# Sixteen experts' down-projection weights asked for by ScalarE on its own DMA queue instead of by SyncE

## The chip, the cores and the metric

The kernel runs on one core of one Trainium2 chip. A core has TensorE (PE) for matmuls, VectorE (DVE), ScalarE (ACT) and GpSimd (POOL) for everything else, and SyncE (SP), which here only issues transfers. Sixteen DMA engines carry all transfers of the core. The metric is the device time of one execution in microseconds (us).

## The reference, cut to what matters

The program is one block with a gated recurrence, a long convolution and a mixture of experts, followed by two layers with attention and dense feed-forward parts. The change touches the experts alone:

```python
h = rmsnorm(x, g_ffn[l])
aff = jax.nn.softmax((h @ w_router[l]).astype(f32), axis=-1)
vals, idx = lax.top_k(jnp.swapaxes(aff, 1, 2), cap)      # 16 experts, 32 tokens each
xe = h[bidx, idx]
gt = jnp.einsum('becd,edf->becf', xe, w_gate[l])         # 1024 -> 2048
up = jnp.einsum('becd,edf->becf', xe, w_up[l])           # 1024 -> 2048
ye = jnp.einsum('becf,efd->becd', jax.nn.silu(gt) * up, w_down[l])   # 2048 -> 1024
x = x + jnp.zeros_like(x).at[bidx, idx].add((ye * vals[..., None]).astype(dt))
```

Beside the experts the kernel also computes the keys and values of the later memory attention, `mem_n @ wkv`, one piece per expert.

## The kernel before, in words

Everything is fp32. Each expert needs three weight matrices of 8 MB, which are read from HBM in slots of 1 MB: 8 gate slots, 8 up slots and 8 down slots, `ESLOTS` = 24. A gate or up slot is 128 rows of 2048 numbers, 8 KB each; a down slot is 2 x 128 rows of 1024 numbers, 4 KB each. Slots land in a ring of `ERING` = 16 buffers (L434), so slot s takes the buffer of slot s - 16. Its down slots therefore take the buffers of the same expert's gate slots, the next expert's gate slots those of the up slots, and the next up slots those of the down slots. Each buffer has its own landing semaphore, `e_land`; TensorE counts the slots that it has consumed in `slots_done`.

SP issues all slots in the order in which they are consumed (L3035 to L3070): the first 16 ahead of the stage, then in a loop over pairs of experts it waits, for each slot, until the slot 16 places earlier is consumed, and issues. After the last gate slot of an expert it also waits until the memory projection of the expert before is made (`kv_made`) and issues one slot of `x_wkv` (`kv_slot`).

TensorE works an expert in this order (L977 to L1058): it gathers the 32 tokens (L996), multiplies gate slots 0 to 3, gathers the rest, multiplies the other gate slots and the 8 up slots (`wide`, L1006), turns the product `silu(gate) * up` (L1021), makes a memory projection (L1035), multiplies the down slots in four pairs (L1043) and adds the result to the tokens' sums (L1058). A slot or a pair is begun when it has landed.

ScalarE does for each expert (`expert`, L1828): the Silu of the gate product as soon as all 8 gate slots are consumed, a copy of the turned product (`actT`), which TensorE waits for before the memory projection, a copy of the projection, a copy of half the expert's result, and the issue of a 256 KB store of keys or values (`kv`, L1849) on its own DMA queue. An engine runs its instructions in order, and an issue that the queue does not accept yet holds everything behind it.

After the stage SP streams the slots of the first feed-forward layer through four of the same buffers (L3071).

Of the kernel before, what the change touches and what calls it, by code (L numbers as in the profile page):

```python
# [30 lines left out]
ERING = 16  # L31
ESLOTS = 24
PAIR = 2 * ESLOTS
EXPERTS, CAP, FE = 16, 32, 2048
# [323 lines left out]
def program(nc, A, out):  # L358
    ctx = ExitStack()
    with ctx:  # L360
# [11 lines left out]
        def S(name):  # L372
            if name not in sems:
                sems[name] = ctx.enter_context(nc.semaphore(name))
            return sems[name]
# [28 lines left out]
        def at(kib, *shape, parts=P):  # L404

            n = math.prod(shape)
            v = scr[0:parts, int(kib * 256):int(kib * 256) + n]
            assert kib * 256 + n <= SCR
            names = " ".join("abcd"[:len(shape)])
            return v if len(shape) == 1 else v.rearrange(  # L410
                f"p ({names}) -> p {names}", **{k: s for k, s in zip("abcd", shape)})
# [4 lines left out]
        def cst(name, n):  # L416
# [6 lines left out]
        plan, MOE, after = stream_plan()  # L423
# [10 lines left out]
        e_ring = [at(48 + 8 * i, SLOT) for i in range(6)] + [r[:, :] for r in ring] + [  # L434
            r[:, :] for r in (e_hi0, e_lo0, e_hi1, e_lo1)] + [hx[:, i * SLOT:(i + 1) * SLOT] for i in range(2)]
        assert len(e_ring) == ERING and PAIR % ERING == 0 and EXPERTS % 2 == 0 and MOE % RING == 0
        FREE = AFTER - ERING
        e_land = [S(f"expert_landed{i}") for i in range(ERING)]
        slots_done = S("slots_done")
# [25 lines left out]
        def paired(v):  # L465
            return v.rearrange("p (g c) -> p g c", g=2)
# [39 lines left out]
        def m2(bank):  # L506
            return bank[:, :].rearrange("p (m t) -> p m t", m=2)
# [1018 lines left out]
        def _(act):  # L1526
# [3 lines left out]
            def copy(o, i):  # L1530
                return act.activation(o, i, ACT.Copy)  # L1531
# [293 lines left out]
            act.activation(rmem, psd[1][:, 0:T], ACT.Sqrt, bias=eps_col, scale=1.0 / D).then_inc(S("mem_rooted"), 1)  # L1825
            act.drain().then_inc(S("kv_stage_free"), 16)

            def expert(pair, e, keys):  # L1828

                    first = MOE + e * ESLOTS  # L1830
                    act.wait_ge(slots_done, PAIR * pair + first + 8)
                    act.activation(sg_e, psd[0][:, :], ACT.Silu).then_inc(S("sg_e"), 1)  # L1832
                    act.wait_ge(S("turned"), 2 * pair + e + 1)
                    copy(actT[:, :, :], psd[0][:, :].rearrange("p (b n) -> p b n", b=4)).then_inc(S("actT"), 1)
                    act.wait_ge(S("kv_made"), 2 * pair + e + 1)
                    if keys:
                        act.activation(k_sq, m2(psd[0]), ACT.Square).then_inc(S("k_squared"), 1)
                    act.wait_ge(S("kv_stage_free"), 32 * pair + 16 * e + 16)
                    copy(kv_st, psd[0][:, :]).then_inc(S("kv_read"), 1)
                    act.wait_ge(slots_done, PAIR * pair + first + ESLOTS)  # L1840
                    copy(ye[:, 0, :], psd[2][:, :]).then_inc(S("ye_ready"), 1)
                    if keys:
                        act.wait_ge(S("k_summed"), 2 * pair + e + 1)
                        act.activation(k_rs, psd[1][:, 0:T], ACT.Sqrt, bias=eps_col,
                                       scale=1.0 / 256).then_inc(S("k_root"), 1)
                        act.wait_ge(S("k_scaled"), 2 * pair + e + 1)
                    else:
                        act.wait_ge(S("kv_read"), 2 * pair + e + 1)
                    act.dma_start(kv[e, bass.ds(pair, 1), :, :].rearrange("a p c -> (a p) c"),  # L1849
                                  kv_st).then_inc(S("kv_stage_free"), 16)  # L1850
# [1157 lines left out]
        @block.sync  # L3008
        def _(sp):
            def slot(n, src, words=SLOT):  # L3010

                if n >= RING:
                    sp.wait_ge(lo_cut, 2 * (n - RING + 1))
                sp.dma_start(ring[n % RING][:, 0:words], src).then_inc(land[n % RING], 16)

            sp.dma_start(x[:, :, :], A["xT"].rearrange("(k p) t -> p k t", p=P)).then_inc(S("x_in"), 16)
            sp.dma_start(con[:, :], A["consts"]).then_inc(S("con_in"), 16)
            sp.dma_start(par[:, :], A["params"]).then_inc(S("par_in"), 16)
            for n, (_, _, name, i) in enumerate(plan):
                slot(n, A[name][i])  # L3020

            def expert_slot(s, pair):

                e8, t = 16 * pair + 8 * (s // ESLOTS), s % ESLOTS
                dst = e_ring[s % ERING]
                if t < 16:
                    src = A["w_gate" if t < 8 else "w_up"][bass.ds(e8 + t % 8, 1), :, :]
                    src = src.rearrange("a p c -> (a p) c")
                else:
                    src = A["w_down"][bass.ds(e8 + t - 16, 1), :, :, :].rearrange("a i p c -> p (a i) c")  # L3030
                    dst = dst.rearrange("p (i c) -> p i c", i=2)
                sp.dma_start(dst, src).then_inc(e_land[s % ERING], 16)  # L3032


            for s in range(ERING):  # L3035
                if s == ERING_SCR:
                    sp.wait_ge(S("z_cut"), 4)
                elif s == ERING_SCR + 5:
                    sp.wait_ge(S("merged"), 4)
                elif ERING_RING <= s < ERING_RING + RING:  # L3040
                    sp.wait_ge(lo_cut, 2 * (MOE - RING + s - ERING_RING + 1))
                elif s == ERING_CUT:
                    sp.wait_ge(slots_done, MOE - 1)
                elif s == ERING_CUT + 2:
                    sp.wait_ge(slots_done, MOE)
                expert_slot(s, 0)

            def kv_slot(l, j):

                sp.dma_start(kv_w, A["x_wkv"][l, bass.ds(j, 1), :, :].rearrange("a p c -> (a p) c")).then_inc(  # L3050
                    S("kv_w_landed"), 16)

            XB.was_read(sp, ("token_sq",))
            kv_slot(0, 0)
            with sp.Fori(0, EXPERTS // 2 - 1) as pair:
                for s in range(ERING, PAIR + ERING):
                    sp.wait_ge(slots_done, PAIR * pair + (MOE + s - ERING + 1))
                    expert_slot(s, pair)
                    if s == 16 + ERING - 1:
                        sp.wait_ge(S("kv_made"), 2 * pair + 1)  # L3060
                        kv_slot(1, pair)
                    if s == ESLOTS + 16 + ERING - 1:
                        sp.wait_ge(S("kv_made"), 2 * pair + 2)
                        kv_slot(0, pair + 1)
            for s in range(ERING, PAIR):
                sp.wait_ge(slots_done, PAIR * (EXPERTS // 2 - 1) + MOE + s - ERING + 1)
                expert_slot(s, EXPERTS // 2 - 1)
                if s == 16 + ERING - 1:
                    sp.wait_ge(S("kv_made"), EXPERTS - 1)
                    kv_slot(1, EXPERTS // 2 - 1)  # L3070
            for m, (_, _, name, (l, i, *kh)) in enumerate(after):  # L3071
                n = AFTER + m
                if m < RING:
                    sp.wait_ge(slots_done, FREE + ERING_RING + m + 1)
                else:
                    sp.wait_ge(lo_cut, 2 * (dense_at[n - RING] + 1))
                src, dst = A[name][l, i], ring[n % RING][:, :]
                if n in paired_slots:
                    tiles = (i, i + FSTEPS + 1, FSTEPS) if kh else (2 * (i // 2), 2 * (i // 2) + 2, 1)
                    part = kh[0] if kh else 1 - i % 2 if name == "mix_out" else i % 2  # L3080
                    src = A[name][l, tiles[0]:tiles[1]:tiles[2], :, part * 1024:(part + 1) * 1024].rearrange("g p c -> p g c")
                    dst = paired(dst)
                elif name.endswith("_wo") and name.startswith("ffn"):
                    src = src.rearrange("i p c -> p i c")
                    dst = dst.rearrange("p (i c) -> p i c", i=2)
                elif name == "mix_in" and i == 10:
                    src, dst = src[:, 0:KD * P], dst[:, 0:KD * P]
                sp.dma_start(dst, src).then_inc(land[n % RING], 16)
            for i in range(4):
                XB.was_read(sp, ("seam", "final", i))  # L3090
                sp.dma_start(turned_to(out.rearrange("(k p) t -> p k t", p=P), i), turned_to(sq, i)).then_inc(S("out_stored"), 16)
            sp.wait_ge(S("out_stored"), 64)
# [84 lines left out]
```

## Time and profile before

| | us |
|---|---|
| runs of the kernel before | 2630.36, 2626.06, 2630.59 (median 2630.36) |
| profiled execution | 2633.14 |
| its span, first to last instruction | 2631.4 |
| expert stage, first down issue to last down pair | 396 to 1357 |
| TensorE busy, whole span | 2312.9 (88%) |
| mean HBM rate, whole span | 254 GB/s |

The profile shows one execution. An instruction has a start, a duration and, where its engine stood idle before it, what ended the idle time. `SPq` and `ACTq` are the issue of a transfer on SP's and ACT's queue; its duration is the time until the queue has accepted it. The time to landing counts from the start of the issue to the last byte. In the tables of DMA queues, q1 is SP's, q10 ACT's and q0 GpSimd's. A packet is one row of a transfer, and small packets signal its completion.

### The profile page before, as it was taken

Reading aid. Unit: us, or ns where it says so; the run is one execution under the profiler, and the core shown is the slowest. Engines: PE = TensorE matmul, PEld = TensorE weight load, DVE = VectorE, ACT = ScalarE, POOL = GpSimd, SP = SyncE. Lnnn points to the kernel's source line nnn. Section 1 sums busy time; section 2 is a strip of 40 time slices with the busy share of each in tenths; the row PEclk is TensorE's granted clock in tenths of the full one; section 3 lists DMA queues with packets and bytes.
Section 4 is the critical chain, followed back from the end, with each engine's and each line's share of the span. In section 5 each row is a group of like instructions: output and inputs, shape, how many; then the busy total and the mean of one; then the engine's idle time right before and its main releaser. Section 6 shows DMA issues by size and latency. Waiting matters only on the chain.

```text
span 2631.4 us, 37287 instructions
## 1 busy us (share of the span) xinstructions
PE 2312.9 (88%) x15288; PEld 1646.0 (63%) x15288; DVE 1069.1 (41%) x1681; ACT 857.0 (33%) x1348; POOL 77.1 (3%) x87
## 2 busy tenths in 40 slices
PE   7998998777777777777679999899999999899999
PEld 7996593233322232232248888788888889778887
DVE  7767760000000000000025566565456457565544
ACT  4483140000010000000034455355445445544543
POOL 0000012000000000000000001000000000200000
PEclk9999999888898888888879999999999999898999
DMA  6434089999999999999986552144556554033553
GB/s 241 175 133 145 2 335 403 424 425 425 425 425 425 425 424 425 425 425 426 425 340 219 188 176 105 39 156 144 191 182 211 186 184 158 26 113 101 188 188 116
DMA packets 133202, 669.15 MB, mean 254 GB/s; under 512 B 10826, under 2 KB 14069, under 8 KB 89168
## 3 DMA queue, kind: packets, MB, share of 16 engines
q1 hardware_dynamic: 127760, 650.14, 63.8%
q0 software_dynamic: 3008, 12.96, 1.4%
q10 hardware_dynamic: 2304, 4.20, 0.4%
q8 instruction: 96, 1.57, 0.2%
q14 instruction: 34, 0.28, 0.0%
HBM read 662.01 MB, written 5.24 MB: 254 GB/s over the span
## 4 chain that ended last, share of the span: by engine, by line
PE 59%; DMA 22%; SPq 6%; DVE 5%; issue 3%; ACT 2%; DVEq 2%; POOLq 1%; ACTq 0%; POOL 0%
PE psd L641 22%; PE psd L635 10%; PE psx L641 9%; DMA ring<-in_w_up 8%; SPq L3032 6%; DMA ring<-in_w_down 5%; DMA hx<-in_w_down 3%; PE psd L1006 2%; DMA hx<-in_w_up 2%; DMA ring<-in_w_gate 2%; PE psx L1058 2%; PE psd L1043 1%; DVE scr L2082 1%; PE psd L996 1%; PE psx L1299 1%
## 5 line engine op out<-in xcount | busy, mean ns | idle before, releaser
L2082 DVE TENSOR_TENSOR w_lo<-ring,w_hi 128x1024 fp32r<-128x1024 f32 x436 | 515.9, 1221 | 392.7 <-ACT w_hi L1542 391.8
L1542 ACT ACTIVATE w_hi<-ring 128x1024 fp32r<-128x1024 f32 x436 | 437.0, 1048 | 474.2 <-PE psd L641 248.7
L641 PE MATMUL psd<-w_hi,h_cut 128*128 128x512 f32 x1536 | 481.7, 395 | 3.5 <-DVE h_cut L2082 3.5
L635 PE MATMUL psd<-h_cut,w_hi 128*128 128x256 f32 x1824 | 336.6, 287 | 11.7 <-DVE h_cut L2082 7.5
L641 PEld LDWEIGHTS psd<-w_hi,h_cut 128*128 128x128 f32 x1536 | 284.4, 189 | 60.7 <-DVE h_cut L2082 4.4
L641 PE MATMUL psd<-w_lo,h_cut 128*128 128x512 f32 x768 | 300.5, 391 | 0.0
L635 PEld LDWEIGHTS psd<-h_cut,w_hi 128*128 128x128 f32 x1824 | 287.7, 194 | 16.6 <-issue 13.9
L635 PE MATMUL psd<-h_cut,w_lo 128*128 128x256 f32 x912 | 260.1, 285 | 0.0
L641 PE MATMUL psx<-w_hi,halves 128*128 128x512 f32 x704 | 218.2, 391 | 0.0
L1531 ACT ACTIVATE scr<-psd 128x512 f32<-128x512 f32 x48 | 28.6, 596 | 573.4 <-PE psd L1021 357.0
L2082 DVE TENSOR_TENSOR scr<-psd,scr 128x512 f32<-128x512 f32 x20 | 13.8, 691 | 430.6 <-PE psd L1006 430.5
L1006 PE MATMUL psd<-scr 128*32 128x512 f32 x768 | 127.4, 773 | 63.7 <-DMA scr<-in_w_up 56.1
L635 PEld LDWEIGHTS psd<-h_cut,w_lo 128*128 128x128 f32 x912 | 176.9, 194 | 0.0
L641 PEld LDWEIGHTS psd<-w_lo,h_cut 128*128 128x128 f32 x768 | 144.7, 188 | 30.9
L641 PEld LDWEIGHTS psx<-w_hi,halves 128*128 128x128 f32 x704 | 131.3, 188 | 26.6
L1006 PE MATMUL psd<-ring,scr 128*32 128x512 f32 x512 | 85.7, 766 | 60.3 <-DMA ring<-in_w_up 42.7
L641 PE MATMUL psx<-w_lo,halves 128*128 128x512 f32 x352 | 137.2, 390 | 0.0
L2579 DVE COPY scr<-psd 128x512 f32<-128x512 f32 x16 | 11.1, 692 | 291.7 <-PE psd L1043 291.7
L1531 ACT ACTIVATE scr<-psx 128x192 f32<-128x192 f32 (+3 forms) x141 | 59.8, 433 | 179.5 <-PE psx L885 64.2
L1006 PEld LDWEIGHTS psd<-scr 128*32 128x32 f32 x768 | 20.2, 121 | 152.3 <-DMA scr<-in_w_up 122.9
L1006 PEld LDWEIGHTS psd<-ring,scr 128*32 128x32 f32 x512 | 12.5, 119 | 123.3 <-DMA ring<-in_w_up 85.5
L1832 ACT ACTIVATE scr<-psd 128x512 f32<-128x512 f32 x16 | 9.6, 597 | 229.5 <-PE psd L1006 229.5
(391 smaller groups left out, 2912.9 us busy)
## 6 DMA issues: line engine op xcount, KB each, us to landing
ring<-in_ffn_wi SPq DMA_DIRECT2D x88, 1024.0 KB, 5.3
scr<-in_w_gate SPq DMA_DIRECT2D x48, 1024.0 KB, 19.9
scr<-in_w_down SPq DMA_DIRECT2D x48, 1024.0 KB, 22.6
scr<-in_w_up SPq DMA_DIRECT2D x48, 1024.0 KB, 26.8
ring<-in_ffn_wo SPq DMA_DIRECT2D x44, 1024.0 KB, 4.9
ring<-in_w_gate SPq DMA_DIRECT2D x32, 1024.0 KB, 19.0
ring<-in_w_up SPq DMA_DIRECT2D x32, 1024.0 KB, 26.7
ring<-in_w_down SPq DMA_DIRECT2D x32, 1024.0 KB, 22.9
```

The source lines that it names most:

```text
L635: mm = pe.matmul(o, w[u], a[:, v, :], start=start and i == 0, stop=stop and i == 2, **kw)
L641: mm = pe.matmul(o, a[:, u, :], w[v], start=start and i == 0, stop=stop and i == 2)
L996: mm = pe.matmul(psd[1][:, k * CAP:(k + 1) * CAP], h_tok[:, tt, k * P:(k + 1) * P], onehot[:, tt, bass.ds(2 * pair + e, 1), :].rearrange(" ...
L1006: mm = pe.matmul(psd[t // 8][32 * j:32 * j + 32, :], xs[:, t % 8, :], e_ring[s % ERING][:, j * 512:(j + 1) * 512], start=(t % 8 == 0), sto ...
L1043: mm = pe.matmul(psd[2 + half][32 * j:32 * j + 32, :], actT[:, kt_ % 4, 32 * (kt_ // 4):32 * (kt_ // 4) + 32], down_rows(n)[:, j % 2, half ...
L1058: pe.matmul(acc[b][:, :], PT[:, tt * P:(tt + 1) * P], ye[:, half, :], start=False, stop=False, skip_group_check=True).then_inc(S("moe_sum" ...
L1299: mm = pe.matmul(tri(b, n)[r, q, :], MATS[lhs][p][r, q, :], rhs(p, q)[r, :], start=True, stop=True)
L1531: return act.activation(o, i, ACT.Copy)
L1542: act.activation(hi, src, ACT.Copy).then_inc(hi_cut, 1)
L2082: return dve.tensor_tensor(o, a, b, op)
L2579: dve.tensor_copy(ye[:, 1, :], psd[3][:, :]).then_inc(S("ye_ready"), 1)
L3032: sp.dma_start(dst, src).then_inc(e_land[s % ERING], 16)
```

## The change: the down slots move from SP's order to ACT's

ACT gets a function `down_slot`, and issues the eight down slots of an expert right behind the Silu of that expert. ACT's wait for the Silu, that eight gate slots are consumed, is also what frees the eight buffers. SP's loops skip the down slots (`t` from 16 to 23); its gate, up and memory slots stay in their order and keep their waits. TensorE's and DVE's instructions stay the same.

```diff
+            def down_slot(pair, e, t):
+
+                at = (e * ESLOTS + 16 + t) % ERING
+                act.dma_start(e_ring[at].rearrange("p (i c) -> p i c", i=2),
+                              A["w_down"][bass.ds(16 * pair + 8 * e + t, 1), :, :, :].rearrange("a i p c -> p (a i) c")
+                              ).then_inc(e_land[at], 16)
+
             def expert(pair, e, keys):
 
                     first = MOE + e * ESLOTS
                     act.wait_ge(slots_done, PAIR * pair + first + 8)
                     act.activation(sg_e, psd[0][:, :], ACT.Silu).then_inc(S("sg_e"), 1)
+                    for t in range(8):
+                        down_slot(pair, e, t)
                     act.wait_ge(S("turned"), 2 * pair + e + 1)
...
                 for s in range(ERING, PAIR + ERING):
-                    sp.wait_ge(slots_done, PAIR * pair + (MOE + s - ERING + 1))
-                    expert_slot(s, pair)
+                    if s % ESLOTS < 16:
+                        sp.wait_ge(slots_done, PAIR * pair + (MOE + s - ERING + 1))
+                        expert_slot(s, pair)
                     if s == 16 + ERING - 1:
                         sp.wait_ge(S("kv_made"), 2 * pair + 1)
                         kv_slot(1, pair)
```

On ACT, in the loop over pairs at the second expert, before (`scr<-psd` is the Silu's output from its bank of sums):

```order
L1832 ACTIVATE scr<-psd 128x512 [waits slots_done]
L1833 REGISTER_ALU
L1531 ACTIVATE scr<-psd 128x512 [waits turned]
L1837 ACTIVATE scr<-psd 128x512 [waits kv_made]
L1838 REGISTER_ALU
L1531 ACTIVATE scr<-psd 128x512 [waits kv_stage_free]
```

The same place now (`ring`, `e_w_hi` and `hx` are buffers of the ring of 16):

```order
L1839 ACTIVATE scr<-psd 128x512 [waits slots_done]
L1831 ISA
L1831 DMA ring<-in_w_down 128x2x1024
...
L1831 DMA e_w_hi<-in_w_down 128x2x1024
...
L1831 DMA hx<-in_w_down 128x2x1024
L1842 REGISTER_ALU
L1531 ACTIVATE scr<-psd 128x512 [waits turned]
L1846 ACTIVATE scr<-psd 128x512 [waits kv_made]
```

Eight issues stand between the Silu and the copy of the turned product.

On SP, in the same loop, from the last up slot of an expert to the first gate slot of the next, before:

```order
L3032 DMA ring<-in_w_up 128x2048 [waits slots_done]
L3057 REGISTER_ALU
L3032 DMA ring<-in_w_down 128x2x1024 [waits slots_done]
...
L3032 DMA e_w_hi<-in_w_down 128x2x1024 [waits slots_done]
...
L3032 DMA hx<-in_w_down 128x2x1024 [waits slots_done]
...
L3032 ISA [waits slots_done]
L3032 DMA scr<-in_w_gate 128x2048
```

And now:

```order
L3035 DMA ring<-in_w_up 128x2048 [waits slots_done]
L3061 REGISTER_ALU
L3035 ISA [waits slots_done]
L3035 DMA scr<-in_w_gate 128x2048
L3061 REGISTER_ALU
```

The eight down issues, each with its own wait, have gone from between up and gate.

## Rows read from the trace of the kernel before

**Rows 1.** The page, rate of the DMA in 40 slices of the span.

```profile
GB/s 241 175 133 145 2 335 403 424 425 425 425 425 425 425 424 425 425 425 426 425 340 219 188 176 105 39 156 144 191 182 211 186 184 158 26 113 101 188 188 116
```

**Rows 2.** Table by stretch: stretch, its length, busy us by engine, clock, DMA share, GB/s.

```profile
core 0: us, PE busy (x) PEld busy (x) DVE busy (x) ACT busy (x) POOL busy (x), PEclk, DMA share, GB/s
396.00:1358.00 962.00, 716.74 (x4320) 287.83 (x4312) 66.21 (x135) 70.28 (x99) 17.55 (x17) 0.85 1.01 424
```

**Rows 3.** Line L1832, the Silu: all executions, then the second (min/median/max ns, start us).

```profile
L1832 ACT ACTIVATE scr<-psd x16: 597/597/597, 404.5 to 1314.4; 128x512 f32<-128x512 f32 x16
...
L1832 ACT ACTIVATE scr<-psd x1: 597/597/597, 446.2 to 446.2; 128x512 f32<-128x512 f32 x1
```

**Rows 4.** DMA issues: count, size of each, median us to landing.

```profile
scr<-in_w_up SPq DMA_DIRECT2D x48, 1024.0 KB, 26.8
...
hx<-in_w_down SPq DMA_DIRECT2D x16, 1024.0 KB, 17.9
```

**Rows 5.** Timeline, 700 to 770 us: start, us, engine line, [idle before and releaser].

```profile
715.13 0.60 ACT L1531 ACTIVATE scr<-psd 128x512 f32<-128x512 f32 x1 [24.17 <-PE psd L1021]
...
715.86 8.44 PE L1035 MATMUL psd<-sq,scr 128*128 128x256 f32 x32 [0.33 <-ACT scr L1531]
...
731.38 1.92 PE L1043 MATMUL psd<-hx,scr 128*32 128x512 f32 x16 [1.80 <-DMA hx<-in_w_down]
...
734.21 3.63 PE L1058 MATMUL psx<-scr 128*128 128x512 f32 x8
...
740.01 3.64 PE L1006 MATMUL psd<-scr 128*32 128x512 f32 x32 [0.47 <-DVE scr L2566]
...
745.93 1.92 PE L1006 MATMUL psd<-scr 128*32 128x512 f32 x16 [0.38 <-DVE scr L2566]
```

**Rows 6.** Line L3032, SP's slot issues: min/median/max ns, first and last start.

```profile
L3032 SPq DMA_DIRECT2D scr<-in_w_down x48: 372/3895/9675, 396.2 to 1269.6; - x48
L3032 SPq DMA_DIRECT2D scr<-in_w_up x48: 332/1984/6678, 424.8 to 1303.0; - x48
...
L3032 SPq DMA_DIRECT2D ring<-in_w_down x32: 373/2082/6060, 403.8 to 1314.0; - x32
```

**Rows 7.** Line L1849, ACT's kv stores.

```profile
L1849 ACTq DMA_DIRECT2D kv<-scr x16: 338/338/432, 435.3 to 1357.5; - x16
```

**Rows 8.** DMA queues, 742.1 to 745.7 us: packets, MB, share of 16 engines.

```profile
q1 hardware_dynamic: 171, 1.26, 82.9%
q10 hardware_dynamic: 144, 0.26, 18.9%
```

**Rows 9.** Line L1849: the store at 1357.5, then the one at 738.7.

```profile
L1849 ACTq DMA_DIRECT2D kv<-scr x1: 338/338/338, 1357.5 to 1357.5; - x1
...
DMA to landing us min/median/max: 5.8/5.8/5.8
...
L1849 ACTq DMA_DIRECT2D kv<-scr x1: 338/338/338, 738.7 to 738.7; - x1
...
DMA to landing us min/median/max: 7.3/7.3/7.3
```

**Rows 10.** DMA queues, 738.7 to 742.1 us, just after a kv issue.

```profile
q1 hardware_dynamic: 203, 1.45, 101.0%
```

**Rows 11.** Timeline of TensorE, 1355 to 1367 us: the last down pair.

```profile
1355.39 1.92 PE L1043 MATMUL psd<-hx,scr 128*32 128x512 f32 x16 [1.38 <-DMA hx<-in_w_down]
```

**Rows 12.** Table by stretch, two stretches with up slots.

```profile
702.00:708.00 6.00, 5.00 (x24) 0.41 (x16) 0.00 (x0) 0.00 (x0) 0.00 (x0) 0.50 1.00 422
708.50:711.30 2.80, 1.06 (x8) 0.16 (x8) 0.00 (x0) 0.00 (x0) 0.00 (x0) 1.00 0.99 413
```

**Rows 13.** Timeline of TensorE, 703 to 712 us.

```profile
706.42 1.93 PE L1006 MATMUL psd<-scr 128*32 128x512 f32 x8 [0.50 <-DMA scr<-in_w_up]
708.87 1.06 PE L1006 MATMUL psd<-ring,scr 128*32 128x512 f32 x8 [0.52 <-DMA ring<-in_w_up]
```

**Rows 14.** Timeline of SP, 396 to 398.5 us: its first down issues.

```profile
396.18 2.11 SPq L3032 DMA_DIRECT2D scr<-in_w_down  x3
```

More of the change, by code:

```diff
@@ L3024, in expert_slot @@
                 e8, t = 16 * pair + 8 * (s // ESLOTS), s % ESLOTS
[L3025 to L3032, printed above, removed]
+                src = A["w_gate" if t < 8 else "w_up"][bass.ds(e8 + t % 8, 1), :, :]
+                sp.dma_start(e_ring[s % ERING], src.rearrange("a p c -> (a p) c")).then_inc(e_land[s % ERING], 16)
             for s in range(ERING):
@@ L3065, in _ @@
             for s in range(ERING, PAIR):
-                sp.wait_ge(slots_done, PAIR * (EXPERTS // 2 - 1) + MOE + s - ERING + 1)
-                expert_slot(s, EXPERTS // 2 - 1)
+                if s % ESLOTS < 16:
+                    sp.wait_ge(slots_done, PAIR * (EXPERTS // 2 - 1) + MOE + s - ERING + 1)
+                    expert_slot(s, EXPERTS // 2 - 1)
                 if s == 16 + ERING - 1:
```

## The prediction

> **What bounds the kernel now.** I read the page's forty slices first [rows 1]: from the eighth to the twentieth the DMA moves 424 to 426 GB/s without a break. That is the expert stage. The table by stretch gives 424 GB/s at a DMA share of 1.01 from 396 to 1358 us, with TensorE busy for 717 of the 962 us [rows 2]: whatever neither brings bytes forward nor stops them is hidden there. The chain of waits would put part of this on SP's issues, but an SP that waits in front of a full queue costs nothing.
>
> Next the beat of the stage. The Silu of an expert runs when its eight gate slots are consumed; I call this instant G. It runs 16 times, at 404.5 us first and at 1314.4 last [rows 3], so 15 steps take 909.9 us. The first step is short, because 16 slots were loaded ahead (the second Silu is at 446.2 [rows 3]); the other 14 take 868.2, that is 62.0 us each. An expert moves 24 slots and one memory slot of 1 MB, and 25 x 1.0486 MB at 424 GB/s is 61.8 us: the beat is the DMA's. One slot is 2.47 us. Over 16 engines a gate or up slot is 8 rows of 8 KB per engine (0.309 us a row) and a down slot 16 rows of 4 KB (0.155 us).
>
> Why does the DMA never starve? Each slot is requested when the slot 16 places before it is consumed, so up to 16 are always asked for, and a slot lands 18 to 27 us after its issue [rows 4], seven to eleven slots behind.
>
> Then TensorE's own chain in one steady expert [rows 5]. From the landing of the last down pair (731.4) it does the pair, the sums into the accumulators (734.2), the gather, four gate slots (740.0, 3.64 us for four), the second gather, and the other four (from 745.9). With all eight gates in place it would end at 745.9 + 3.6 = 749.5: **18.2 us from the last down to the next G**. A memory projection takes 8.4 us, the copy of the turned product ahead of it 0.6, and a down pair 1.9.
>
> **What the change does, part by part.**
>
> *Issue cost.* 128 down issues leave SP and go to ACT behind the Silu. On SP the down issues last 372 ns where nothing holds them and 2.1 to 3.9 us in the median, the up issues 2.0 us [rows 6], since the queue accepts a slot only when older ones have left. ACT's kv stores take 338 ns [rows 7]. Eight free issues are 3 us per expert, beside a wait for the up product that ACT has anyway: 0. What costs is when the bytes are asked for, and with whom they share.
>
> *The request moves.* Before, down slot t was asked for when gate t was consumed, thus a slot at a time and in line between this expert's up and the next one's gate. Now all eight are asked for at G. SP, no longer behind them, asks for the next gates as soon as ups are consumed. By the time of G all 16 slots that SP had out may have landed, for SP needs consumed ups and downs to ask for more. If so the DMA idles until ACT's batch starts, and the batch then competes with everything SP can ask for.
>
> *How the two queues share.* The 144 packets of a 256 KB kv store stand beside 171 packets of SP's queue in 3.6 us [rows 8]: one packet of ACT's for about one of SP's, whatever their size. With 4 KB rows beside it a store lands in 5.8 us, with 8 KB rows in 7.3 [rows 9]; nine turns times the difference of 0.154 us is 1.4 us, so the turn is one row. A down row of 4 KB therefore takes turns with a gate row of 8 KB: 0.464 us a pair, and the downs get a third of the bandwidth. From the kv issue to its first packet some 3.4 us pass, since in the 3.4 us after one of these issues only SP's queue has packets [rows 10]; I take that for the downs too, though SP's own start may be nearer 1 us.
>
> The Trainium skill, "DMA: Bandwidth & Descriptors", section "Queues, rings and completion order", says that an engine takes turns between queue rows by whole packets, typically of 9 to 17 descriptors. A slot here has 8 or 16 rows per engine, so by that rule the queues would alternate slot by slot, with equal bytes, and the sum below would come out near no change. The two kv landings of 5.8 and 7.3 us speak for single rows.
>
> *One step, counted from G.* The 8 up slots have landed; TensorE consumes them at 0.91 us each, and SP issues the next gates from G + 0.9, rows flowing from about G + 2.2. Downs flow from G + 0.6 (Silu) + 0.3 + 3.4 = G + 4.4. The 64 gate rows: 7 alone, 57 in turns, done at G + 30.9, with 57 of 128 down rows moved.
>
> What SP sends then depends on ACT. After the gates SP waits for the memory projection of this expert, and after that for consumed down slots. The projection needs ACT's copy of the turned product, which stands behind ACT's eight issues. How much a queue accepts: an up slot lands 26.8 us after its issue began, of which 2.0 are the issue; 24.8 us are ten slots, 80 rows per engine. A down in the last buffer lands after 17.9 [rows 4], less about 2.1 of issue 15.8, over six downs or about 100 rows. I take 85, so the eighth down is accepted when 128 - 85 = 43 rows have left: 43 x 0.464 = 20 us, ACT is free at G + 24.4. Copy 0.6, projection 8.4: made at G + 33.6, the memory slot flows at G + 34.6. SP's queue was empty for 3.7 us, in which 24 down rows pass alone; 81 are through. The other 47 take turns with the memory slot and with the ups that the first pairs free (pair 0 at G + 35.5, two more slots with each pair): 21.8 us, so the last down lands at G + 56.4. With 18.2 behind it the **step is 74.6 us, I take 75**, instead of 62. At the end of it the DMA has little left to fetch and stands idle for some 13 us: that is the loss.
>
> *Sum.* G of the last expert: 404.5 + 15 x 75 = 1529.5. That expert is better off than now: no next gates compete, so downs take 4.4 + 19.8, with two FFN slots in between 29 us, and the last pair ends at G + 31. That makes 1560.5. Before, it ended at 1355.4 + 1.9 = 1357.3 [rows 11]. **+203 us.** The rest of the program is untouched. The profiled execution took 2633.1 (span 2631.4), 2.8 above the median of 2630.4; so 2833 against the median, and I say 2835.
>
> *The bounds.* If the queue accepts all eight downs at once, the projection is made at G + 20, SP never runs dry, all 128 rows take turns from G + 4.4: last down at G + 64, step 82, +308 (2938). If three downs must leave first (48 rows), SP is dry for 6 us and the step is 70, +128; a little more waiting and it is 67, +83 (2713). Within 1 us of ACT's delay the step moves by 2 the other way. TensorE's clock could add: after short waits a wide slot took 1.93 us at granted 0.50 (1.2 GHz) against 1.06 at 1.00 (2.4 GHz) [rows 12, 13], and the new wait for the last down is longer; 0 to 3 us a step, taken as 0 since the same chain runs now behind waits.
>
> **The rivals.**
> - *Smaller loss.* ACT sits in its issues for so long that SP sends only the gates beside the downs: 57 rows in turns, 71 alone at 0.155 are through at G + 42. Then the chain is 60 to 67 us, and the sum +8 to +83. For it: issues of up to 10 us on SP [rows 6]. Against: ACT's queue is empty at G, and SP's is refilled by the first pairs.
> - *Not slower.* The queues alternate slot by slot. Place: the 8 downs beside the 8 gates. From G + 4.4 sixteen slots of 2.47 us pass, so the last down lands at G + 44; with 18.2 the step is 62, and the DMA is full again. What remains is the start: the DMA gets its first down at about 405 instead of 396.2 [rows 14], 9 us, less the two FFN slots (5 us) that now come ahead of the last downs: +4, no change that can be told (2634). It decides if the last down lands before G + 44. Against: the kv landings [rows 9]. This is what the rule of the Trainium skill named above would make here.
> - *A bare queue change.* Same bytes at the same 424 GB/s, so no change: 2630. It needs the DMA to have work at every moment; after the last down only 17 slots less those already moved remain, and it takes ten of them to cover 18.2 + 4.4 us. SP moves eight gates for certain and about five more. Against, then.
> - *Faster.* ACT's queue served wholly first. Even then the bytes start 9 us later and the last ups land last; 2625 is the most that I could argue.
>
> **Chances.** Forecast, with steps of 67 to 82 us: 0.76. Smaller loss: 0.10. Above 2945 (all eight at once and the lower clock): 0.05. Slot by slot or a bare queue change: 0.06, of which 0.05 within 0.2%. Faster by whatever I miss: 0.03. A difference under 0.2% (5 us) can't be told from none here. So slower 0.92, same 0.05, faster 0.03. The range is 2705 to 2945.
>
> **What will show it.** If right: Silu to Silu at about 75 us; ACT's down issues of 0.4 us at first and of several us for the last ones; downs landing 30 to 55 us after issue, gates within 15 to 30; TensorE waiting on downs, hardly on ups; DMA rate in the stage near 350 GB/s with a hole before each batch. If Silu to Silu is 62 and no hole is there, sharing is not by rows and I am wrong; if it is above 80, the queue took all eight.

## The result and the profile after

The changed kernel takes 2844.19 us (median of 6 runs, 2839.59 to 2846.77); beside it the kernel before took 2628.44 (6 runs, 2623.47 to 2633.17). The ratio is 1.0818, with an interval of 1.0805 to 1.0831: 216 us slower, where 2835 was forecast. The profiled execution took 2841.0 with a span of 2839.3.

The page of the changed kernel, the rate of the DMA in the 40 slices of the span:

```profile
GB/s 239 162 176 67 116 313 352 338 346 347 366 373 373 350 355 344 348 351 350 351 340 345 198 183 176 142 32 149 147 182 191 204 190 174 101 44 137 163 193 119
```

Where the kernel before holds 424 to 426 for thirteen slices [rows 1], this one holds 338 to 373 for sixteen. The table by stretch of the whole expert stage says it in one row (columns as in [rows 2]):

```profile
396.00:1572.00 1176.00, 683.75 (x4321) 318.28 (x4313) 66.29 (x135) 70.38 (x100) 17.40 (x17) 0.78 0.85 349
```

The bytes are the same, the DMA's share has gone from 1.01 to 0.85. The Silu, now line L1839, gives the beat:

```profile
L1839 ACT ACTIVATE scr<-psd x16: 597/597/598, 404.4 to 1533.7; 128x512 f32<-128x512 f32 x16
```

(1533.7 - 404.4) / 15 is 75.3 us a step, against 62.0 in [rows 3]. The landings of the changed kernel (count, size of each, median us from issue to landing):

```profile
scr<-in_w_gate SPq DMA_DIRECT2D x48, 1024.0 KB, 14.8
scr<-in_w_down ACTq DMA_DIRECT2D x48, 1024.0 KB, 21.0
...
ring<-in_w_down ACTq DMA_DIRECT2D x32, 1024.0 KB, 27.8
```

The last two downs of each expert, in `hx`, have a median of 44.5 us. The chain of waits (start us, us, what) goes, in the kernel before, through gates, ups and downs in pieces of 18 to 29 us:

```profile
588.78 17.92 DMA hx<-in_w_down
619.88 26.70 DMA hx<-in_w_up
```

Now it names a down in nearly every step:

```profile
641.48 44.48 DMA hx<-in_w_down
716.63 44.73 DMA ring<-in_w_down
790.95 45.48 DMA hx<-in_w_down
866.11 45.60 DMA ring<-in_w_down
```

Those four are about 75 us apart: some 45 us of such a step pass between the issue of one down slot and its landing.

One step from close by, G = 781.85. First ACT (timeline: start, us, engine line, what, [idle before and releaser]):

```profile
781.85 0.60 ACT L1839 ACTIVATE scr<-psd 128x512 f32<-128x512 f32 x1 [9.56 <-PE psd L1006]
782.00 0.94 ACTq L1831 DMA_DIRECT2D ring<-in_w_down  x2
783.10 0.38 ACTq L1831 DMA_DIRECT2D e_w_hi<-in_w_down  x1
...
784.78 0.41 ACTq L1831 DMA_DIRECT2D e_w_lo<-in_w_down  x1
785.35 12.36 ACTq L1831 DMA_DIRECT2D hx<-in_w_down  x2
797.82 0.60 ACT L1531 ACTIVATE scr<-psd 128x512 f32<-128x512 f32 x1 [15.38 <-issue]
```

Six issues of about 0.4 us, then 12.36 us for two: the queue is full, and the copy of the turned product stands behind them until G + 16. Then TensorE and SP in the same step:

```profile
798.55 9.68 PE L1035 MATMUL psd<-sq,scr 128*128 128x256 f32 x32 [8.12 <-ACT scr L1531]
808.16 1.92 PE L1043 MATMUL psd<-ring,scr 128*32 128x512 f32 x16
808.40 0.33 SPq L3053 DMA_DIRECT2D scr<-in_x_wkv  x1
...
822.09 1.07 PE L1043 MATMUL psd<-e_w_hi,scr 128*32 128x512 f32 x2 [10.29 <-DMA e_w_lo<-in_w_down]
...
836.56 3.64 PE L1043 MATMUL psd<-hx,scr 128*32 128x512 f32 x16 [10.84 <-DMA hx<-in_w_down]
...
841.61 3.60 PE L1058 MATMUL psx<-scr 128*128 128x512 f32 x8
...
847.38 3.64 PE L1006 MATMUL psd<-scr 128*32 128x512 f32 x32 [0.47 <-DVE scr L2575]
...
857.02 0.60 ACT L1839 ACTIVATE scr<-psd 128x512 f32<-128x512 f32 x1 [9.31 <-PE psd L1006]
```

TensorE waits three times: for ACT's copy (8.1 us), for the third down pair (10.3) and for the last one (10.8). When the last pair has come, at G + 54.7, it goes through sums, gather and gate slots without another wait for the DMA, to the next G at 857.02. The table by stretch shows what the DMA does in that time:

```profile
787.00:835.00 48.00, 19.41 (x102) 10.31 (x94) 1.12 (x2) 1.68 (x3) 0.00 (x0) 0.67 1.02 425
836.00:848.00 12.00, 10.97 (x52) 5.51 (x56) 3.62 (x5) 3.64 (x4) 0.00 (x0) 0.78 0.89 358
848.00:858.10 10.10, 9.72 (x95) 4.04 (x88) 0.74 (x3) 0.60 (x1) 0.00 (x0) 1.00 0.00 0
```

Full rate while it has work, and then 10.1 us with not a byte, until the first rows of the next batch come in 1.1 us behind the next G: all that SP may ask for has landed, and the downs are asked for only at G.

Last the sharing, which the whole sum hangs on. DMA queues, 790 to 830 us (packets, MB, share of 16 engines):

```profile
q1 hardware_dynamic: 1535, 11.13, 65.9%
q10 hardware_dynamic: 1530, 5.87, 35.8%
```

1535 packets of SP's queue to 1530 of ACT's: these are the rows, with the small packets that signal completion among them. The turns are single rows: right after SP's first rows, from 787 to 788 us, the two queues send 33 and 32 packets, about two of each per engine.

```profile
q1 hardware_dynamic: 33, 0.27, 63.7%
q10 hardware_dynamic: 32, 0.13, 31.8%
```

So the 4 KB rows get a third of the bytes. The Trainium skill, "DMA: Bandwidth & Descriptors", section "Queues, rings and completion order", has turns by packets of typically 9 to 17 descriptors; by that rule, with the 8 or 16 rows of a slot on one engine as such a packet, the bytes of the two would stand near 1:1 here. They stand at 1.9:1, so in this kernel the measurement decides against it.

### The profile page after: what moved, and what is told of

Same layout as the page of the kernel before. It is cut to its first block, busy times and chain, and to the rows that moved or that the text cites. A ratio compares the mean times of both kernels' runs of the same rounds, so it can differ in the third digit from the quotient of the medians.

```text
span 2839.3 us, 37265 instructions
## 1 busy us (share of the span) xinstructions
PE 2273.7 (80%) x15288; PEld 1671.5 (59%) x15288; DVE 1069.1 (38%) x1681; ACT 857.3 (30%) x1348; POOL 77.0 (3%) x87
## 4 chain that ended last, share of the span: by engine, by line
PE 60%; DMA 25%; DVE 5%; ACTq 4%; ACT 2%; DVEq 1%; issue 1%; another core or an unknown queue 1%; SPq 0%
PE psd L641 20%; DMA hx<-in_w_down 12%; PE psd L635 11%; DMA ring<-in_w_down 10%; PE psx L641 8%; PE psd L1006 4%; ACTq L1831 4%; DMA scr<-in_w_down 3%; PE psd L1043 2%; PE psx L1058 2%; PE psd L996 2%; DVE scr L2091 1%; PE psx L1299 1%; PE psx L885 1%; DVE w_lo L2091 1%
## 5 line engine op out<-in xcount | busy, mean ns | idle before, releaser
L1531 ACT ACTIVATE scr<-psd 128x512 f32<-128x512 f32 x48 | 28.6, 596 | 808.8 <-PE psd L1043 511.3
L1043 PE MATMUL psd<-scr 128*32 128x512 f32 x384 | 58.0, 745 | 85.6 <-DMA scr<-in_w_down 85.6
L1043 PE MATMUL psd<-e_w_hi,scr 128*32 128x512 f32 x128 | 47.2, 877 | 95.0 <-DMA e_w_lo<-in_w_down 95.0
L1043 PE MATMUL psd<-ring,scr 128*32 128x512 f32 x256 | 44.0, 822 | 86.8 <-DMA ring<-in_w_down 86.8
L1043 PE MATMUL psd<-hx,scr 128*32 128x512 f32 x128 | 28.8, 1048 | 81.1 <-DMA hx<-in_w_down 81.1
L1006 PE MATMUL psd<-scr 128*32 128x512 f32 x768 | 87.2, 594 | 6.9 <-DVE scr L2575 6.9
L1043 PEld LDWEIGHTS psd<-scr 128*32 128x32 f32 x384 | 13.0, 126 | 119.9 <-issue 119.9
```

The source lines that it names most:

```text
L1006: mm = pe.matmul(psd[t // 8][32 * j:32 * j + 32, :], xs[:, t % 8, :], e_ring[s % ERING][:, j * 512:(j + 1) * 512], start=(t % 8 == 0), sto ...
L1043: mm = pe.matmul(psd[2 + half][32 * j:32 * j + 32, :], actT[:, kt_ % 4, 32 * (kt_ // 4):32 * (kt_ // 4) + 32], down_rows(n)[:, j % 2, half ...
```

## The experiments

My theory: the loss is a product of two things. The downs are asked for in a batch only at G, and in that batch they share row by row with rows twice their size. Either remedy should give nearly all of it back. The rivals: ACT, held in its issues, delays TensorE; or 4 KB rows are slow as such; or the late request alone is the loss.

**e1_act_rows8k: the changed kernel with equal rows.** The weights lie in HBM so that a down slot is 128 rows of 8 KB; order, waits and queues stay as changed.

```diff
-act.dma_start(e_ring[at].rearrange("p (i c) -> p i c", i=2),
-              A["w_down"][bass.ds(16 * pair + 8 * e + t, 1), :, :, :].rearrange("a i p c -> p (a i) c")
+act.dma_start(e_ring[at],
+              A["w_down"][bass.ds(16 * pair + 8 * e + t, 1), :, :].rearrange("a p c -> (a p) c")
```

> The changed kernel, but w_down lies in HBM so that a down slot is 128 rows of 8 KB like a gate slot; still issued by ACT in a batch of eight behind the Silu. Theory (turns by rows): a turn now gives the downs as many bytes as the gates. From the changed kernel's step: the downs have 3.7 us alone (12 of 64 rows at 0.309 us), the other 52 rows take 52 x 0.618 = 32 us, so the last down lands at G + 37 instead of G + 54; with a chain of 20.5 us the step would be 57, under the DMA's 62, so steps of 62 us and a total of 2628 + 4 to + 12 us (2632 to 2640). Rival (lateness alone: the batch is asked for too late, whoever shares): steps stay near 75, total near 2840. Rival (ACT held in its issues): 64 rows fit into the queue, so the hold goes here as well; it expects steps of 75 - 6 = 69 us at best, total near 2750.

Measured: 2645.08 us (4 runs), ratio to the kernel before 1.0059 (1.0037 to 1.0082). Of 216 us 201 are gone. Its DMA queues, 785 to 815 us:

```profile
q1 hardware_dynamic: 883, 6.45, 50.8%
q10 hardware_dynamic: 880, 6.36, 50.1%
```

Again packet for packet, and now with nearly equal bytes. The Silu of this kernel, all and the second:

```profile
L1839 ACT ACTIVATE scr<-psd x16: 597/597/598, 406.0 to 1340.9; 128x512 f32<-128x512 f32 x16
...
L1839 ACT ACTIVATE scr<-psd x1: 597/597/597, 466.1 to 466.1; 128x512 f32<-128x512 f32 x1
```

The second stands at 466.1 instead of 446.2 [rows 3]. The first two steps take 60.2 and 65.2 us where before they took 41.6 and 57.5; the other 13 average 62.3 and 62.4. So what remains is no loss per expert but one at the start; I read it as the lead of the 16 slots that were loaded ahead, which is gone. That is 26 us at the last G; some of it returns after it, and 15 are left.

**e5_sp_rows8k: the kernel before with the same 8 KB rows**, the control for e1.

> The kernel before (everything on SP's one queue), with the down slots in rows of 8 KB as in the first experiment. The control for it: there steps went from 75 to 62 us. Theory (turns by rows): one queue takes no turns, so row size matters only for the rate; the stage moves 424 GB/s with a third of its bytes in 4 KB rows, and if longer rows carry a few per cent more, 128 slots of 2.47 us (316 us) gain at most some 10 us: 2618 to 2630. Rival (longer rows are faster as such, which is what the first experiment showed): a gain of a like size per step, far below 2600, or a stage rate well above 424 GB/s.

Measured: 2625.88 (12 runs), ratio 0.9995 (0.9982 to 1.0008): no change. On one queue, which takes no turns, row size costs nothing here. The rival that 4 KB rows are slow as such falls.

**e2_act_six_two: the changed kernel with the copy out of ACT's hold.** The last two downs are issued behind the copy that TensorE waits for.

```diff
-                    for t in range(8):
+                    for t in range(6):
                         down_slot(pair, e, t)
                     act.wait_ge(S("turned"), 2 * pair + e + 1)
                     copy(actT[:, :, :], psd[0][:, :].rearrange("p (b n) -> p b n", b=4)).then_inc(S("actT"), 1)
+                    for t in range(6, 8):
+                        down_slot(pair, e, t)
```

> The changed kernel, but ACT issues six downs behind the Silu, then copies the turned product, and issues the last two behind the copy. The first six are accepted without a hold in the changed kernel, so the copy is no longer 7 us late and the projection is made some 7 us sooner. Theory (turns by rows): SP's queue never runs dry before the downs are through in the changed kernel anyway, so an earlier projection only lets SP ask sooner for what already waits; steps stay at 75, total 2844 +- 12. Rival (ACT's hold is the loss): steps fall by about 7 us, total near 2844 - 15 x 7 = 2739.

Measured: 2843.92 (4 runs), 1.0798 (1.0778 to 1.0818) against the kernel before: as slow as the changed one. ACT in the step with G = 783.59, and TensorE:

```profile
783.59 0.60 ACT L1839 ACTIVATE scr<-psd 128x512 f32<-128x512 f32 x1 [9.54 <-PE psd L1006]
...
791.99 0.60 ACT L1531 ACTIVATE scr<-psd 128x512 f32<-128x512 f32 x1 [7.80 <-PE psd L1021]
792.13 7.50 ACTq L1831 DMA_DIRECT2D hx<-in_w_down  x2
...
792.71 7.17 PE L1035 MATMUL psd<-sq,scr 128*128 128x256 f32 x32 [0.54 <-ACT scr L1531]
...
838.36 3.64 PE L1043 MATMUL psd<-hx,scr 128*32 128x512 f32 x16 [10.71 <-DMA hx<-in_w_down]
```

The copy comes at G + 8.4 instead of G + 16, TensorE's wait for it has gone from 8.1 to 0.5 us, and the last pair still begins at G + 54.8. The 8 us only move to the next wait, 8.1 us for the second down pair. ACT is still held for 7.5 us, but behind the copy, and free at 799.6; its next work, the copy of the projection, starts at 799.9 and waits for TensorE. This rival falls.

**e3_sp_late: the kernel before, with the downs as late.** One queue, but each down waits until all eight gate slots are consumed.

```diff
-                    sp.wait_ge(slots_done, PAIR * pair + (MOE + s - ERING + 1))
+                    s_ = s // ESLOTS * ESLOTS + 23 if s % ESLOTS >= 16 else s
+                    sp.wait_ge(slots_done, PAIR * pair + (MOE + s_ - ERING + 1))
```

> The kernel before (everything on SP's one queue, in the old order), but SP waits before the first down of an expert until all eight gate slots are consumed, as ACT does in the changed kernel. Late, but no second queue. Theory (turns by rows): the downs stand ahead of the next gates in one line, so nothing shares with them; at G the eight ups (20 us) are still queued or under way and the DMA stays full. Steps of 62, total 2628 to 2642. Rival (lateness alone): the batch is as late as in the changed kernel, so total near 2840.

Measured: 2638.32 (6 runs), 1.0034 (1.0017 to 1.0052). Its table by stretch:

```profile
396.00:1360.00 964.00, 724.74 (x4300) 293.32 (x4296) 65.54 (x134) 69.68 (x98) 18.25 (x17) 0.83 1.01 420
```

The DMA stays full. Late requests alone cost 9 us, and these fall at the start: the DMA moves 0 GB/s from 396 to 400 us and 3 from 400 to 406, where the kernel before has 206 and 418, and from the third Silu on the steps are 62.2. SP's queue keeps the downs ahead of the next gates, so nothing overtakes them. This rival falls too.

**e4_act_early: the changed kernel with early requests.** ACT issues down t when gate t is consumed, and does the Silu after the eight.

```diff
-                    act.wait_ge(slots_done, PAIR * pair + first + 8)
-                    act.activation(sg_e, psd[0][:, :], ACT.Silu).then_inc(S("sg_e"), 1)
                     for t in range(8):
+                        act.wait_ge(slots_done, PAIR * pair + first + t + 1)
                         down_slot(pair, e, t)
+                    act.activation(sg_e, psd[0][:, :], ACT.Silu).then_inc(S("sg_e"), 1)
```

> The changed kernel, but ACT issues down slot t as soon as gate slot t is consumed, and the Silu follows the eight issues. Own queue and turns by rows stay; only the request comes earlier, up to 9 us (the gates of an expert are consumed within that time in the changed kernel). Theory (turns by rows, with a batch that comes too late): the downs then have some 9 to 13 us alone instead of 3.7, which is 35 to 55 more of 128 rows without a partner and 16 to 25 us less until the last down; the step falls to the DMA's 62 to 65, total 2632 to 2680. Rival (the second queue itself, or turns whenever both have work, decides): steps of 72 to 75, total 2800 to 2844. Rival (ACT's hold): the Silu is now behind the issues as well; 2844 or more.

Measured: 2658.07 (4 runs), 1.0104 (1.0081 to 1.0127). Its table by stretch:

```profile
800.00:900.00 100.00, 60.03 (x365) 28.14 (x364) 7.00 (x12) 9.36 (x13) 0.00 (x0) 0.80 1.02 426
```

Two queues and 4 KB rows beside 8 KB rows, packet for packet as before (387 to 392 from 840 to 850 us), and the DMA is full. So unequal rows alone are not the loss either: 188 of the 216 us go when the request comes earlier. Of the 28 us left most lie in the first two steps, as in e1; from the third Silu on the steps are 62.9.

**e6_sp_holds: the changed kernel with the competitor held back.** SP asks for the next gates only when this expert's memory projection is made; the memory slot goes ahead of them.

```diff
-                    if s % ESLOTS < 16:
-                        sp.wait_ge(slots_done, PAIR * pair + (MOE + s - ERING + 1))
-                        expert_slot(s, pair)
-                    if s == 16 + ERING - 1:
+                    if s == ESLOTS:
                         sp.wait_ge(S("kv_made"), 2 * pair + 1)
                         kv_slot(1, pair)
...
+                    if s % ESLOTS < 16:
+                        sp.wait_ge(slots_done, PAIR * pair + (MOE + s - ERING + 1))
+                        expert_slot(s, pair)
```

> The changed kernel (downs by ACT behind the Silu, 4 KB rows), but SP asks for the memory slot and the next gates only once the memory projection of the expert is made, so that the downs have nothing to share with for that long. Theory (turns by rows): the eight downs go alone, 1.2 + 8 x 2.5 = G + 21; the projection is made at about G + 19, the nine slots behind it take 22 us, so G + 42 to G + 45 for the last gate; the ups are still to come behind it, so the DMA is full again but for a few us per step: steps of 62 to 65 us, total 2630 to 2690. Rival (the batch is late, so time is lost whatever SP does): SP's asking later still adds to the loss, steps above 75, total over 2844.

Measured: 2706.17 (4 runs), 1.0283 (1.0263 to 1.0303), 16 us above the expected range: the loss falls from 216 to 78 us, less than I thought. From the second Silu on the step is 66.3, not 62. Its last up slot and its projection in the step with G = 917.35, and the table by stretch, show why:

```profile
942.39 1.93 PE L1006 MATMUL psd<-hx,scr 128*32 128x512 f32 x8 [1.95 <-DMA hx<-in_w_up]
...
947.11 9.22 PE L1035 MATMUL psd<-scr,x 128*128 128x256 f32 x32 [0.34 <-ACT scr L1531]
```

```profile
923.00:952.00 29.00, 18.04 (x67) 6.36 (x68) 1.12 (x2) 0.60 (x1) 0.00 (x0) 0.51 1.02 422
952.00:958.00 6.00, 6.00 (x37) 4.01 (x39) 0.00 (x0) 0.60 (x1) 0.00 (x0) 1.00 0.31 102
```

The downs now share with this expert's own ups, and the last up is multiplied only at G + 25. The projection ends at G + 39, by then everything asked for has landed, and the DMA runs at 102 GB/s for 6 us, which against 424 is a loss of some 4.5. The order was mended and a new hole made, by a wait that I had put in.

Together: with one queue (e3), equal rows (e1) or an early request (e4) the DMA stays full (420, 419 and 416 GB/s from 396 to 1300 us) and 96% (e3), 93% (e1) or 87% (e4) of the loss is gone. With the copy out of ACT's hold (e2) nothing is gone. No version is faster than the kernel before, and e5 alone is level with it.

## Why the prediction was right, point by point

*Sharing by single rows*: right, 1535 to 1530. It was argued from one small store, 144 packets beside 171, and it decided between 2835 and 2634.

*Requests at G and the hole*: right. Expected was a hole of some 13 us a step; the trace has 10.1 us at zero, and 12 us at 358 GB/s ahead of them, which against 424 are 1.9 us more; with 0.9 us for the batch's first 3.5 us, at 317 GB/s, that makes 12.9. The step of 75 was 75.3.

*ACT's hold*: the mechanism right, the term mis-sized. ACT was free at G + 16, forecast G + 24.4. The queue's room of 85 rows per engine was right: from G until the eighth down was accepted, at 797.71, ACT's queue sent

```profile
q10 hardware_dynamic: 718, 2.81, 48.1%
```

and 2.81 MB are 43 rows of 4 KB per engine, as forecast. But the downs did not start at G + 4.4 behind flowing gates; they started at G + 1.2, since the first issue began at 782.00 while the Silu still ran, and they had the DMA alone for 3.5 us:

```profile
q10 hardware_dynamic: 284, 1.11, 99.5%
```

That is the only queue with rows from 783 to 786.5 us, though SP had begun to issue gates at 782.86. I had the lag of 3.4 us on the wrong queue: the one that started beside a flowing queue waited, and ACT's, with the DMA idle, started in 1 us. 284 packets are 18 rows per engine; the other 25 of the 43 in turns take 11.6 us, and 1.2 + 3.5 + 11.6 is G + 16.3. A sign that I gave missed for the same reason: downs were to land 30 to 55 us after their issue, and the medians go from 18.7 to 44.5.

*SP's queue dry for 3.7 us*: wrong. The projection was made at G + 26.4, not at G + 33.6, and SP did not run dry: its last gates landed at about 817, behind the issue of the memory slot at 808.40. Of its own this would have lengthened the step; the downs' earlier start took it back. The last pair began at G + 54.7, where its landing was forecast at G + 56.4.

*The chain behind it*: 18.2 forecast, 857.02 - 836.56 = 20.5 measured. Taken as 0 was that the clock may fall in the longer wait, with a bound of 3 us. It did, as the table by stretch shows:

```profile
836.00:841.00 5.00, 4.44 (x18) 1.47 (x19) 0.69 (x1) 0.69 (x2) 0.00 (x0) 0.50 0.92 388
841.00:857.00 16.00, 15.15 (x111) 7.77 (x114) 3.67 (x7) 2.95 (x3) 0.00 (x0) 0.99 0.38 147
```

After 10.8 us of waiting the granted clock is 0.50 (1.2 GHz), the pair takes 3.64 us instead of 1.92 [rows 5], and then it is back at 0.99. So the step of 75 came out of two errors that cancel, -1.7 before the last pair and +2.3 behind it.

*The tail*: the last G was at 1533.7 (forecast 1529.5), and the last pair ended not 31 but 37.4 us later:

```profile
1567.43 3.64 PE L1043 MATMUL psd<-hx,scr 128*32 128x512 f32 x16 [5.55 <-DMA hx<-in_w_down]
```

From 1540 to 1567 us SP's queue moved 4.19 MB, four feed-forward slots, where I had counted two; two more are 5 us, and the pair itself took 1.7 us longer. The downs' earlier start of some 3 us works the other way, and about as much is not accounted for, beyond that the DMA moved 399 GB/s in these 27 us and not 424. The last pair's end moved from 1357.3 to 1571.1, by 213.8 us. The span of the two profiled executions moved by less, 207.9 us (2839.3 against 2631.4), so that 6 us came back behind the stage, most of it near the end of the program; that is no more than runs of one kernel differ by, and why is not shown.

*The rivals*: "not slower" needed the last down before G + 44, and it came at G + 54. Its step of 62 us is what equal rows give in e1, though with a start that costs 26 us; its 9 us at the start are what e3 shows. "Smaller loss" needed an ACT held so long that SP sends only gates beside the downs; ACT was free at G + 16, and memory and up slots went out beside the downs as well. "A bare queue change" fell with the hole, and "faster" with the turns.

## What to carry to other kernels

A queue is also an order. When part of a stream moves to a second queue, its rows take turns with whatever else is out, so ask what it will meet, with rows of what size, and whether someone waits for the smaller ones. Look at the moment of the request first: a request that comes only when everything before it has landed leaves the DMA empty, and here the same lateness cost 9 us on one queue, 15 on two with equal rows, and 216 on two with rows of half the size.

## What the runs showed of the hardware that was not expected

A queue whose neighbour is idle had its first rows about 1 us after the issue (782.0 to 783); the one that started beside it 3.6 us after (782.86 to 786.5). The same in the next step: issued at 857.16 with rows after 858, and issued at 858.04 with rows after 861. So the lag lay with the queue that came second, here SP's and in the trace before ACT's [rows 10]; in e1 ACT's came second at 778.14 and had its first rows 2 to 3 us later. And an issue that meets a full queue is no small thing for a computing engine: two issues held ACT for 12.4 us, though here, by e2, this cost nothing.
